# The first down projection as seven block products, with weight sums made by GpSimd ahead of it

**Profiler page.** How to read it: one execution, slowest core, us unless ns; L and a number is a source line. 1 busy time by engine, 2 the same in 40 slices (tenths; PEclk the granted TensorE clock), 3 DMA queues, 4 the chain that set the end, 5 groups by cost and what they waited for, 6 DMA issues and landing times.

```text
span 671.8 us, 12542 instructions; the slowest of 8 cores (667.9 to 671.8 us)
## 1 busy us (share of the span) xinstructions
PE 660.3 (98%) x4094; PEld 625.0 (93%) x4094; DVE 497.2 (74%) x698; ACT 344.1 (51%) x519; POOL 102.2 (15%) x94
## 2 busy tenths in 40 slices
PE   8999999999999999999999999999999999999995
PEld 8999999999999999999999999999989788888874
DVE  4899998788878887888733244782897557899885
ACT  5964433532343244364634324453763655987763
POOL 0213212321231132100101101431103001000000
PEclk9999999999999999999999999999999999999999
DMA  8523222222222222144666444444995369999991
GB/s 218 176 59 104 80 79 81 79 80 81 78 80 79 95 69 80 42 126 125 190 184 202 147 137 132 151 128 144 292 308 152 113 159 300 330 341 301 344 318 55
DMA packets 36127, 104.77 MB, mean 156 GB/s; under 512 B 4368, under 2 KB 4432, under 8 KB 35936
## 3 DMA queue, kind: packets, MB, share of 16 engines
q1 hardware_dynamic: 34720, 100.55, 48.1%
q10 hardware_dynamic: 752, 2.19, 1.3%
q0 software_dynamic: 592, 1.23, 0.8%
HBM read 103.07 MB, written 0.52 MB: 154 GB/s over the span
## 4 chain that ended last, share of the span: by engine, by line
PE 82%; SPq 8%; DMA 5%; DVE 2%; issue 1%; ACT 1%; POOL 0%; DVEq 0%; POOLq 0%; ACTq 0%
PE ps L1693 24%; PE ps L1695 24%; PE ps L1694 24%; SPq L558 7%; PE ps L1900 4%; DMA raw<-weights_dram 4%; DMA x_raw<-xT_dram 1%; DVE slot L1030 1%; PE ps L1906 1%; PE ps L1717 1%; PE ps L2133 1%; DVE yT L1280 1%; PE ps L1777 0%; PE ps L1723 0%; PE ps L1859 0%
## 5 line engine op out<-in xcount | busy, mean ns | idle before, releaser
L1030 DVE TENSOR_TENSOR slot<-raw,slot 128x1024 fp32r<-128x1024 f32 (+1 forms) x138 | 164.2, 1227 | 87.6 <-ACT slot L624 87.1
L1693 PE MATMUL ps<-x_ops,op 128*128 128x344 f32 x564 | 180.7, 320 | 0.0
L1694 PE MATMUL ps<-x_ops,op 128*128 128x344 f32 x564 | 180.6, 320 | 0.0
L1695 PE MATMUL ps<-x_ops,op 128*128 128x344 f32 x564 | 180.4, 320 | 0.0
L624 ACT ACTIVATE slot<-raw 128x1024 fp32r<-128x1024 f32 (+1 forms) x138 | 141.1, 1050 | 46.5 <-DMA raw<-weights_dram 39.5
L1693 PE MATMUL ps<-h,slot 128*128 128x344 f32 x336 | 107.7, 321 | 0.3
L1695 PE MATMUL ps<-h,slot 128*128 128x344 f32 x336 | 107.5, 320 | 0.0
L1694 PE MATMUL ps<-h,slot 128*128 128x344 f32 x336 | 107.3, 319 | 0.0
L1693 PEld LDWEIGHTS ps<-x_ops,op 128*128 128x128 f32 x564 | 106.0, 188 | 0.3 <-issue 0.2
L1695 PEld LDWEIGHTS ps<-x_ops,op 128*128 128x128 f32 x564 | 105.9, 188 | 0.0
L1694 PEld LDWEIGHTS ps<-x_ops,op 128*128 128x128 f32 x564 | 105.8, 188 | 0.0
(11 more groups left out here) (236 smaller groups left out, 922.3 us busy)
## 6 DMA issues: line engine op xcount, KB each, us to landing
raw<-weights_dram SPq DMA_DIRECT2D x133, 512.0 KB, 9.5
op_raw<-weights_dram SPq DMA_DIRECT2D x80, 256.0 KB, 2.9
x_raw<-xT_dram SPq DMA_DIRECT2D x8, 344.0 KB, 8.5
x1T<-xT_dram SPq DMA_DIRECT2D x8, 344.0 KB, 5.2
raw<-weights_dram SPq DMA_DIRECT2D x4, 384.0 KB, 19.6
plain_raw<-weights_dram SPq DMA_DIRECT2D x4, 256.0 KB, 6.7
band<-band_dram ACTq DMA_DIRECT2D x1, 1024.0 KB, 6.4
plain_raw<-weights_dram SPq DMA_DIRECT2D x1, 512.0 KB, 13.0
```

The source lines that it names most:

```text
L1030: dve.tensor_tensor(filled(u, unit(u, 1)), filled(u, raw(u)), filled(u, unit(u, 0)).bitcast(F32), ALU.subtract)\
L1693: pe.matmul(acc, s[0], m[0], start=first, stop=False)
L1694: pe.matmul(acc, s[0], m[1], start=False, stop=False)
L1695: return pe.matmul(acc, s[1], m[0], start=False, stop=last)
```

**Timings so far.**

| what | us |
|---|---|
| times of the kernel before, two runs | 672.06 and 748.64 (median 710.35) |
| profiled execution, its own time | 673.5 |
| its span, slowest core (eight cores: 667.9 to 671.8) | 671.8 |
| PE busy in the span | 660.3 (98%) |
| DVE / ACT / POOL busy | 497.2 / 344.1 / 102.2 |
| chain that ended last: PE / SP queue / DMA / DVE | 82% / 8% / 5% / 2% |

**Reference program.**

```python
def rmsnorm(x, g):
    return x * lax.rsqrt(jnp.mean(x * x, axis=-1, keepdims=True) + 1e-6) * g

def swiglu(h, w_gate, w_up, w_down):
    return (jax.nn.silu(h @ w_gate) * (h @ w_up)) @ w_down     # 1024 -> 2752 -> 1024

x = x + 0.5 * rmsnorm(swiglu(rmsnorm(x, g_ffn1_pre), w1_gate, w1_up, w1_down), g_ffn1_post)
...                                                            # mixer, second FFN
```

**Change tried.** Down is written as a 2 x 2 block product: the weights (22 tiles of hidden rows by 8 of outputs) in four blocks A11 to A22 of 11 x 4 tiles, the hidden activations in B11 to B22 (11 hidden tiles by one token half), the result by seven products of 44 tiles (`NDOWN`, Strassen's scheme). Five products need a sum of two weight blocks. Four of them (`ADDED`) are made by GpSimd during pairs 3 to 13 of gate and up, in 11 sets of 4 tiles: the four blocks are loaded once more into memory that hidden rows fill later, four sums of 512 columns are made, and these go to the DRAM tensor `w_added`, from which down loads them as units. The fifth (`STAGED`) is made by GpSimd during down from two loads for each unit. The activation sums and their splits are made by VectorE and ScalarE one product ahead (`form_sum`, `form_hi`, `form_lo`). Products accumulate in PSUM where signs allow; other results are copied by ScalarE and summed by VectorE in `x1T`, and the original x is loaded into `x_half`. The odd 22nd hidden tile is padded with zeros and costs three matmuls as the others do (two before).

```diff
+DOWN_W = (("A21", "A22"), ("A22",), ("A11", "A22"), ("A11", "A12"), ("A12", "A22"), ("A11",), ("A11", "A21"))
+STAGED = 2
+ADDED = tuple(p for p in range(NDOWN) if len(DOWN_W[p]) == 2 and p != STAGED)
+DOWN_H = ((("B11",), 1), (("B21", "B11"), -1), (("B11", "B22"), 1), (("B22",), -1), (("B21", "B22"), 1), (("B22", "B12"), -1),
+          (("B12", "B11"), 1))
+F_CHUNKS = ((0, 4), (4, 8), (8, KT2))
+DOWN_BANK = (0, 4, 0, 4, 4, 0, 0)
+DOWN_ADDS_ON = (2, 4, 6)
+DOWN_COPIES, DOWN_SUMS = (0, 2, 3), (1, 4, 5, 6)
+NSTAGE = 5
+SUM_TILES = 4
+NSETS = Q * KT2 // SUM_TILES
+SET_AT = JT - 8
+SET_FROM = PAIR0 + 1
...
+                def load_staged(u):                                   # SyncE
+                    for e in (0, 1):
+                        n = STAGE_NO[u, e]
+                        if n < NSTAGE:
+                            sp.wait_ge(used, GU1)
+                        else:
+                            w_summed(sp, GU1 + STAGED * PER_PRODUCT + (n - NSTAGE) // 2)
+                        for cols, src in unit_runs_at(DOWN_W[STAGED][e], u):
+                            sp.dma_start(stage(u, e)[:, cols], src).then_inc(stage_in[n % NSTAGE], 16)
+                def load_set(s):
+                    if s < 2:
+                        sp.wait_ge(*((used, PLAIN), (t_lo, len(T_ORDER)))[s])
+                    else:
+                        sp.wait_ge(set_out[s % 2], sets_out(s - 1))
+                    for b in BLOCKS:
+                        for cols, src in runs_at(b, SUM_TILES * s, SUM_TILES):
+                            sp.dma_start(set_cells[s % 2][b][:, cols], src).then_inc(set_in[s % 2], 16)
+                def store_set(s):
+                    sp.wait_ge(set_summed, len(ADDED) * (s + 1))
+                    u, at = divmod(s * SUM_TILES, 8)
+                    for n, p in enumerate(ADDED):
+                        sp.dma_start(w_added[n * PER_PRODUCT + u, :, at * P:(at + SUM_TILES) * P], set_cells[s % 2][SET_OUT[p]][:, :])\
+                            .then_inc(set_out[s % 2], 16)
...
                 for j in range(1, JT):
                     load_pair(j)
+                    n = j - SET_FROM
+                    if 0 < n <= NSETS:
+                        store_set(n - 1)
+                    if 0 <= n < NSETS:
+                        load_set(n)
...
+                def set_sums(s):                                      # GpSimd
+                    cells = set_cells[s % 2]
+                    pool.wait_ge(set_in[s % 2], 16 * sum(set_loads(n) for n in range(s % 2, s + 1, 2)))
+                    for p in SET_OUT:
+                        a, b = DOWN_W[p]
+                        pool.tensor_tensor(cells[SET_OUT[p]][:, :], cells[a][:, :], cells[b][:, :], ALU.add).then_inc(set_summed, 1)
+                def staged_sum(u):
+                    for e in (0, 1):
+                        pool.wait_ge(stage_in[STAGE_NO[u, e] % NSTAGE], 16 * STAGE_COUNT[u, e])
+                    pool.wait_ge(used, RAW_AFTER[u] + 1)
+                    a, b = (filled(u, stage(u, e)) for e in (0, 1))
+                    pool.tensor_tensor(filled(u, raw(u)), a, b, ALU.subtract).then_inc(w_sum, 1)
...
                     block_sums(nc.gpsimd, j, SUM_ORDER)
+                    if j - SET_FROM < NSETS:
+                        set_sums(j - SET_FROM)
...
+                def sums_of(p, q):                                    # VectorE
+                    if p not in DOWN_SUMS:
+                        return
+                    hf, row = {1: (0, 1), 4: (0, 0), 5: (1, 0), 6: (1, 1)}[p]
...
+                    x = x1T[:, 2 * q + row, half(hf)]
+                    dve.tensor_tensor(x, x, of_down(p, q), ALU.subtract if p == 5 else ALU.add).then_inc(acc_done, 1)
...
                 def down():                                           # TensorE
-                    for y in range(2 * DT):
-                        hf = y // DT
-                        for f in range(FT):
...
-                            if f < JT:
-                                mm = product(ps[:, b, 0:TH], w, [h[hf][:, part, f, :] for part in (0, 1)], f == 0, False)
-                            else:
-                                pe.matmul(ps[:, b, 0:TH], w[0], h[hf][:, 0, f, :], start=False, stop=False)
-                                mm = pe.matmul(ps[:, b, 0:TH], w[1], h[hf][:, 0, f, :], start=False, stop=True)
...
+                    for p in range(NDOWN):
+                        adds, more = p in DOWN_ADDS_ON, p + 1 in DOWN_ADDS_ON
+                        for q in range(Q):
...
+                            for i in range(KT2):
+                                t = q * KT2 + i
+                                u = GU1 + p * PER_PRODUCT + t // 8
+                                if t % 8 == 0:
+                                    lo_ready(pe, u)
+                                if q == 0:
+                                    c = sum(i >= c1 for _, c1 in F_CHUNKS)
+                                    pe.wait_ge(f_lo, len(F_CHUNKS) * p + c + 1)
+                                if (p, t) == (5, 10):
+                                    chain_sums(0)
...
+                                x = [form_at(p)[:, part if p < NDOWN - 1 else 1 - part, i, :] for part in (0, 1)]
+                                mm = product(of_down(p, q), w, x, i == 0 and not adds, i == KT2 - 1, adds or more)
```

More of the change, by code:

```diff
@@ L74 @@
 GU1 = 2 * JT + 1
+KT2 = FT // 2
+Q = DT // 2
 DOWN1 = FT * DT // 8
+PER_PRODUCT = -(-Q * KT2 // 8)
 CH = 512
@@ L88, in stream_at, with down_at, is_staged, down_cols @@
 def stream_at(u):
-    return u if u < U_DOWN[1] else u - DOWN1
+    return u if u < U_MID else u - U_MID + GU1 + DOWN1
+DOWN_W = (("A21", "A22"), ("A22",), ("A11", "A22"), ("A11", "A12"), ("A12", "A22"), ("A11",), ("A11", "A21"))
[7 more added lines that the diff above has]
+DOWN_COPIES, DOWN_SUMS = (0, 2, 3), (1, 4, 5, 6)
+def down_at(u):
+    return divmod(u - GU1, PER_PRODUCT)
+def is_staged(u):
+    return GU1 + STAGED * PER_PRODUCT <= u < GU1 + (STAGED + 1) * PER_PRODUCT
+def down_cols(u):
+    return slice(0, P * min(8, Q * KT2 - 8 * down_at(u)[1]))
+def down_runs(t0, n_tiles, block):
+    row, col = int(block[1]) - 1, int(block[2]) - 1
+    runs = []
+    for t in range(t0, min(t0 + n_tiles, Q * KT2)):
+        n = FT * (2 * (t // KT2) + row) + KT2 * col + t % KT2
+        if runs and n % 8 and t % KT2:
+            runs[-1][2] += 1
+        else:
+            runs.append([t - t0, n, 1])
+    return runs
+def unit_runs(u, block):
+    return down_runs(8 * down_at(u)[1], 8, block)
+NSTAGE = 5
+STAGE_NO = {(_u, _e): 2 * (_u - GU1 - STAGED * PER_PRODUCT) + _e for _u in range(GU1, U_MID) if is_staged(_u) for _e in (0, 1)}
+STAGE_COUNT = {(_u, _e): sum(len(unit_runs(v, DOWN_W[STAGED][e])) for (v, e), _m in STAGE_NO.items() if _m <= _n and _m % NSTAGE == _n % NSTAGE)
+               for (_u, _e), _n in STAGE_NO.items()}
+F_SUM_COUNT = {}
+for _p in range(NDOWN):
+    for _c in range(len(F_CHUNKS)):
+        if len(DOWN_H[_p][0]) == 2:
+            F_SUM_COUNT[_p, _c] = len(F_SUM_COUNT) + 1
+CHAIN0 = {GU1 + 5 * PER_PRODUCT + 3: (0,), GU1 + 5 * PER_PRODUCT + 4: (1,), GU1 + 5 * PER_PRODUCT + 5: (2,), GU1 + 6 * PER_PRODUCT: (3, 4),
+          GU1 + 6 * PER_PRODUCT + 1: (5,), GU1 + 6 * PER_PRODUCT + 2: (6,), GU1 + 6 * PER_PRODUCT + 3: (7,)}
+ACC_COUNT = {(1, q): q + 1 for q in range(Q)} | {"C11": Q + 1} | {(p, q): Q + 2 + Q * (p - 4) + q for p in (4, 5, 6) for q in range(Q)}
+COPY_COUNT = {(p, q): Q * n + q + 1 for n, p in enumerate(DOWN_COPIES) for q in range(Q)}
 RING1, RING2, RING3 = 4, 9, 12
@@ L122, with loads_of @@
 RAW_CELLS = sorted(set(RAW_CELL.values()))
+def loads_of(u):
+    if u == U_END - 1:
+        return 2
+    if not GU1 <= u < U_MID:
+        return 1
+    p = down_at(u)[0]
+    return 0 if p == STAGED else 1 if p in ADDED else len(unit_runs(u, DOWN_W[p][0]))
+RAW_COUNT = {_u: sum(loads_of(v) for v in range(_u + 1) if RAW_CELL.get(v) == RAW_CELL[_u]) for _u in RAW_CELL}
 SPLIT_COUNT = {_u: sum(1 for v in range(_u + 1) if v in RAW_CELL) for _u in range(U_END)}
@@ L145, with set_loads @@
 PIECE_ORDER = ("A11", "A12", "A21", "A22")
+BLOCKS = ("A11", "A12", "A21", "A22")
+SUM_TILES = 4
+NSETS = Q * KT2 // SUM_TILES
+SET_OUT = {0: "E", 6: "A21", 3: "A11", 4: "A22"}
+SET_AT = JT - 8
+SET_FROM = PAIR0 + 1
+assert SUM_TILES * NSETS == Q * KT2 and SET_FROM + NSETS < SET_AT + 2 and set(SET_OUT) == set(ADDED)
+def set_loads(s):
+    return sum(len(down_runs(SUM_TILES * s, SUM_TILES, b)) for b in BLOCKS)
 def sum_on_pool(j, w):
@@ L258, in layer_program @@
         x1T = over(0, "x1T", [P, DT, TOK])
-        yT = over(4 * DT * TOK, "yT", [P, DT, TOK])
+        x_half = [over(4 * DT * TOK + 4 * DT * TH * n, f"x_half{n}", [P, DT, TH]) for n in (0, 1)]
+        stages = [over(4 * DT * TOK + 4 * D * n, f"stage{n}", [P, D]) for n in range(NSTAGE)]
+        assert 4 * NSTAGE * D <= 4 * DT * TOK
         at = 0
@@ L441, in layer_program, with h_block, form_at, form_part @@
```

(129 more changed lines are left out.)

281 lines of the change are left out of this document (158 added, 123 removed).

**Predicted.** TensorE was taken to bound the kernel before and after the change. 672.0 us, less 18.2 for the matmuls dropped from down, plus 3 for gaps in the pairs and down, gave 657 us, range 653 to 671.

**After the run.** The edit cost 8.5% of the run time.

| | us |
|---|---|
| kernel before, median of 10 runs | 672.9 |
| kernel after, median of 11 runs (725.2 to 735.8) | 729.4 |
| ratio after / before, 95% interval | 1.0847 (1.0807 to 1.0888): slower by 8.5% |
| profiled execution after, its own time / its span | 725.2 / 723.6 |
| down's first matmul, before / after | 301.0 / 348.3 |

What follows compares the result with a forecast made beforehand.

Steps and rivals of the forecast that it cites:

- what was added would stay beside the path but for 3 us: Whole kernel: added sums and splits run beside TensorE's path; small gaps in the pairs and in down add 3 us.
- 116 matmuls fewer, at 157 ns, are 18.2 us.: Down projection: 924 matmuls in place of 1,040, each 157 ns on TensorE's path, so 18.2 us gained, the whole gain.
- The transfers have room.: Gate, up and down: the DMA traffic of 95 to 157 GB/s before leaves room for the added transfers; no time added.
- GpSimd's sums cost VectorE 4 to 5 us in 40, and TensorE 1 to 2 us in all.: Pairs 3 to 13: 44 GpSimd sums raise VectorE from 32.7 to 37 to 38 of 40 us; TensorE gaps total 1 to 2.
- 0.44 us lost for each shared us: Pairs: VectorE's 688-column product takes 1.56 us beside a GpSimd sum, 0.88 alone, so it loses 0.44 us per shared us.
- TensorE stood at 40.00 while VectorE was 38.71 busy: Profile before: TensorE stayed fully busy with VectorE at 38.71 of 40 us, so only small gaps, 1 to 2 us, were expected.
- Down: 1 to 2 us of losses, at the staged sums and the norm sums.: Down: VectorE rises to 30 to 35 of 40 us; 1 to 2 us lost at sixth product, first staged and earlier norm sums.
- The strongest way to the other side: VectorE over a pair's time in all eleven pairs, 13 us; late split weights or block sums in down, 6: 673 us, not faster.

**Why the prediction was wrong.**

It forecast 657 us, 2% faster: down would lose 18.2 us of matmuls, and what was added would stay beside the path but for 3 us. The kernel takes 729.4 us against 672.9. The main cause is that the weight sums stretch gate and up by some 47 us. About half of that is the order of transfers on SyncE's queue (21.8 us, shown by swapping that order alone, 707.6 us). The other half is GpSimd's sums holding up VectorE (23.0 us, shown by making the sums with no set transfers beside them, 704.8 us, and then leaving the sums out, 681.8 us). The new down stage gives back all of its own gain besides.

Below, a pair is the work of gate and up for 128 hidden rows, 13.3 us before the change; a set is the load, four sums and store that GpSimd and SyncE do in each of eleven pairs.

- **116 matmuls fewer, at 157 ns, are 18.2 us.** The count and the price held: where TensorE ran without gaps it still started 255 in 40 us. The gain was spent inside down, as told below.

- **"The transfers have room."** This step failed: the sum had no term for the transfers, and they cost 21.8 us. The room in bytes was there: with loads and stores in place and only the sums left out the kernel took 680.7 us, as it did with no set at all (681.8 us), though the DMA engines were over 0.9 busy. What had no room was the order. SyncE issues in program order, and at the head of each set's stores it waits for GpSimd's last sum, with the next set's loads and the next pair's loads behind it. Two sets of cells were there to let loads run beside sums, but this one queue closed the round at 17.6 us (stores 1.9, issue of the loads 4.7, landing 5.8, sums 5.1) in a pair of 13.3. Bytes and engine time had been costed for each part, but one set's way around was never added up. Issuing the loads first let the round span two pairs: 707.6 us. The sums are a term of the round too; without them it fits and costs nothing.

- **GpSimd's sums cost VectorE 4 to 5 us in 40, and TensorE 1 to 2 us in all.** The mechanism was right, the size was not: the sums alone cost 23.0 us. On average the products that VectorE makes from two operands in SBUF went from 684 to 1,085 ns and its block sums from 689 to 1,219, seven and two in each pair: 3.9 us more on top of 11.1 (89.9 busy of 108), so 15.0 in a pair of 13.3. The sets indeed came 15.2 us apart. In each pair GpSimd was busy 7.2 us more (73.5 of 108 us in rounds of 15.2, against 25.3 in pairs of 13.3), so VectorE lost 0.54 us for each us of it. The prediction had 0.44 us lost for each shared us (a 688-column product, 1.56 us beside a sum, 0.88 alone) times a share of 0.5 to 0.6 of the time in which VectorE reads two such operands: 0.22 to 0.26. Both factors were low. A single product of 512 columns took 1.78 us in place of 0.68, which is 0.62 us lost for each shared us; and the share was that of an undisturbed mix, while delayed instructions fill more of the time (products and block sums alone fill 49 of 108 us without the sums, 70 with them). The single times look like whole instructions taking turns: 1.78 us is close to 0.60 from the start of one such product to the next and 1.25 for a GpSimd sum whose partner is idle. The instruction with a PSUM operand stays at 0.51. The Trainium skill states a rule that bears on this (SBUF — State Buffer, section Who interferes with whom): a VectorE instruction with two SBUF inputs contends with a GpSimd instruction that reads SBUF, because its second input comes through the shared read interface, and one with at most one SBUF input, outside the 2-port modes, does not. Both halves agree with the traces with and without the sums (1,219 against 689 ns; 506 against 508).

- **It is a threshold, not a price for each sum.** With half the sums VectorE was 103.0 of 108 us busy, TensorE lost no matmul in that stretch, and the kernel took 685.2 us (one run), about 3 above the one without. The second half cost some 20 us. The prediction argued that TensorE stood at 40.00 while VectorE was 38.71 busy, which was sound; it only had to be applied to the true load.

- **Down: 1 to 2 us of losses, at the staged sums and the norm sums.** Those places did lose, but far more, and one place was not named. With down changed alone the kernel took 681.8 us where 18.2 us off would be about 653: 29 us lost. The staged sums, which GpSimd makes during down for the third product, are 10.1 us of that (671.7 us without them). Their blocks are loaded into a ring of five cells, two to a sum, and SyncE waits up to 12.9 us for GpSimd to free one; GpSimd's sum in turn stands behind the squares of the norm, for which GpSimd waits in order. TensorE waits 8.1 us for the split weights of this product, the longest 3.8, and its granted clock reads 0.84 over the 21 us that hold the longest waits. With the staged sums gone too the kernel takes 671.7 us against 670.5 before, so 19 us are still lost, and the trace names most of them. 3.0 us go in the third unit of weights, which the prediction did not name: ScalarE now splits it after the last `silu`, whose input comes late (before, the order was the other way round). 3.2 us go at the first norm sums, moved to 4.7 us behind the product they need. 5.4 us go at the second, in the last product; in the 15 us ahead of it VectorE was busy for 14.0, with norm, sums and splits together. 0.8 us goes for one more unit. That is 12.4 us. Behind the three longer waits 40 matmuls start 0.28 to 0.29 us apart, not 0.157, at granted clocks of 0.92, 0.90 and 0.76 in the stretches of 12 to 21 us about these waits, against 1.00 in the whole of down before: about 5 us more. The rest, some 2 us, is not placed. The split of the 19 is read from the trace; no run took these waits away, so their causes are argued and not shown.

- **The strongest way to the other side** was named as 673 us, with the GpSimd sums over VectorE's limit in all eleven pairs and late split weights in down. That is what happened, but the first was priced at 13 us (measured 23), the second at 6 (all losses in down together measured 29), and the round on SyncE's queue (22) was not in it.

The ledger, by median times: 670.5 before, in the last session; 671.7 with the seven products on plain blocks, which is 18.2 us gained and about 19 lost; 10.1 for the staged sums (681.8); 23.0 for GpSimd's 44 sums (704.8); 2.8 for their loads and stores beside them (707.6); 21.8 for the order on the queue (729.4). The last step is 19.8 by the ratios, because the kernel before took 672.9 us beside the changed kernel and 670.9 beside the run with loads first. The 2.8 may be no cost of the transfers: two of those four runs, in which every core's mean granted clock was 0.978 or more, took 704.4 and 705.9 us, as the sums alone did (703.7 to 705.3). The steps were taken in this one order, and down's own part is not the same in every run (its stretch in the trace is 177.8 us with down changed alone and 172.9 in the changed kernel), so each step is good to a few us.

**What to carry to other kernels.**

When work is moved into an engine's idle time, add up one item's whole way around (wait, issue, landing, work, store) on each in-order queue that it passes, and compare that with the period of the loop that it rides in; two buffers help nothing where one queue waits for the old item ahead of loading the new one. GpSimd's idle time is VectorE's time where GpSimd reads SBUF while VectorE reads two operands there: price a GpSimd sum at what it delays in VectorE, sum VectorE's whole period, and take fewer sums where that passes the period. A saving of 3% in TensorE work needs its helpers' order redone as well: here waits of 12.4 us, and about 5 us of lower clock behind them, used it up.

**What the runs showed of the hardware that was not expected.**

- A wait of TensorE costs more than its length. In the changed down without staged sums, 12.4 us of waits went with about 5 us of slower matmuls: 40 of them started 0.28 to 0.29 us apart, against 0.157, behind the waits of 3.0, 3.2 and 5.4 us. The granted clock was 1.00 in the 77 us between the first and the second of these and 0.76 to 0.92 in the stretches about them.
- In the pairs a low clock can hide a shortage. With loads issued first the mean granted clock was 0.81 between 98 and 206 us, between the two levels of 1.2 and 2.4 GHz; TensorE was then 104.6 of 108 us busy and waited little. With the sums alone the clock read 1.00 and TensorE was 97.6 busy. Both started nearly the same number of matmuls (586 and 599), as VectorE, 104.0 busy in both, set the rate. The cores of the one run with loads first show it too: four read a clock of 0.81 and started 586 to 591 matmuls, four read 1.00 and started 590 to 599, and VectorE was 104.0 busy on all eight. "TensorE busy" told nothing of the bound there, its count of matmuls did.
- A mean DMA share of 0.94, with 238 GB/s for 140 us, cost TensorE nothing where the set sums were left out and no round on the queue was longer than a pair.
- A GpSimd sum of 128 x 512 took 1.3 us beside an idle VectorE (in the trace after, where VectorE waits) and mostly 1.7 to 1.8 us beside a busy one: both engines pay for the meeting.
